# Second layer of a two-layer trunk computed for its 256 returned rows only, its 16 meta tokens kept as keys and values

### Which function is being tuned?

```python
D_MODEL, SEQ, DEPTH, N_META, CHUNK = 1024, 256, 2, 16, 64
N_HEADS, QK_NOPE, QK_ROPE, V_HEAD = 16, 64, 32, 64
Q_LORA, KV_LORA = 384, 256
D_FF, N_EXPERTS, TOP_K, D_FF_EXPERT = 2816, 8, 2, 3584
...
def rmsnorm(x, g):
    xf = x.astype(jnp.float32)
    y = xf * lax.rsqrt(jnp.mean(xf * xf, axis=-1, keepdims=True) + NORM_EPS)
    return (y * g.astype(jnp.float32)).astype(x.dtype)

def chunk_ids(pos):
    return jnp.where(pos < N_META, 0, 1 + (pos - N_META) // CHUNK)
...
def shared_latent_kv(x, g_src, w_down, g_latent, w_up, cos, sin):
    bsz, t, _ = x.shape
    hs = rmsnorm(x, g_src)
    ckv = hs @ w_down
    c_lat = rmsnorm(ckv[..., :KV_LORA], g_latent)
    k_pe = rope(ckv[..., KV_LORA:], cos, sin)
    kv = (c_lat @ w_up).reshape(bsz, t, N_HEADS, QK_NOPE + V_HEAD)
    return kv[..., :QK_NOPE], k_pe, kv[..., QK_NOPE:]

def mla_mixer(h, k_nope, k_pe, v, w_dq, g_q, w_uq, w_o, cos, sin, cid):
    bsz, t, _ = h.shape
    c_q = rmsnorm(h @ w_dq, g_q)
    q = (c_q @ w_uq).reshape(bsz, t, N_HEADS, QK_NOPE + QK_ROPE)
    q_nope = q[..., :QK_NOPE]
    q_pe = rope(q[..., QK_NOPE:], cos[:, None, :], sin[:, None, :])
    n_blk = -(-t // Q_BLOCK)
    tp = n_blk * Q_BLOCK
    pad = ((0, 0), (0, tp - t), (0, 0), (0, 0))
    qn_b = jnp.pad(q_nope, pad).reshape(bsz, n_blk, Q_BLOCK, N_HEADS, QK_NOPE).transpose(1, 0, 2, 3, 4)
    qp_b = jnp.pad(q_pe, pad).reshape(bsz, n_blk, Q_BLOCK, N_HEADS, QK_ROPE).transpose(1, 0, 2, 3, 4)
    cid_q = chunk_ids(jnp.arange(tp)).reshape(n_blk, Q_BLOCK)

    def attend(args):
        qn, qp, cq = args
        s = (jnp.einsum('bqhd,bkhd->bhqk', qn, k_nope, preferred_element_type=jnp.float32)
             + jnp.einsum('bqhr,bkr->bhqk', qp, k_pe, preferred_element_type=jnp.float32)) * ATTN_SCALE
        mask = cid[None, :] <= cq[:, None]
        p = jax.nn.softmax(jnp.where(mask, s, MASK_VALUE), axis=-1).astype(v.dtype)
        return jnp.einsum('bhqk,bkhd->bqhd', p, v)

    o = lax.map(attend, (qn_b, qp_b, cid_q))
    o = o.transpose(1, 0, 2, 3, 4).reshape(bsz, tp, N_HEADS * V_HEAD)[:, :t]
    return o @ w_o

def swiglu(h, w1, w3, w2):
    return (jax.nn.silu(h @ w1) * (h @ w3)) @ w2

def moe_swiglu(h, w_router, w1, w3, w2):
    logits = (h @ w_router).astype(jnp.float32)
    top_v, top_i = lax.top_k(logits, TOP_K)
    gates = jax.nn.softmax(top_v, axis=-1)
    dense_gate = jnp.sum(jax.nn.one_hot(top_i, N_EXPERTS, dtype=jnp.float32) * gates[..., None], axis=-2)
    out = jnp.zeros(h.shape, jnp.float32)
    for e in range(N_EXPERTS):
        y = swiglu(h, w1[e], w3[e], w2[e]).astype(jnp.float32)
        out = out + dense_gate[..., e:e + 1] * y
    return out.astype(h.dtype)
...
def reference(x, meta_tokens, norm_mix, norm_ffn, norm_final, rnn_w_in, rnn_conv_w, rnn_conv_b,
              rnn_w_a, rnn_b_a, rnn_w_i, rnn_b_i, rnn_lambda, rnn_w_out, kv_norm_src, kv_w_down,
              kv_latent_norm, kv_w_up, q_w_down, q_latent_norm, q_w_up, attn_w_out,
              ffn_w1, ffn_w3, ffn_w2, moe_router, moe_w1, moe_w3, moe_w2):
    bsz = x.shape[0]
    meta = jnp.broadcast_to(meta_tokens.astype(x.dtype)[None], (bsz, N_META, x.shape[-1]))
    h = jnp.concatenate([meta, x], axis=1)
    t = h.shape[1]
    pos = jnp.arange(t)
    cid = chunk_ids(pos)
...
    k_nope = k_pe = v = None
    for layer in range(DEPTH):
        hn = rmsnorm(h, norm_mix[layer])
        if layer < N_A_LAYERS:
            a = layer
            h = h + recurrent_mixer(hn, rnn_w_in[a], rnn_conv_w[a], rnn_conv_b[a], rnn_w_a[a], rnn_b_a[a],
                                    rnn_w_i[a], rnn_b_i[a], rnn_lambda[a], rnn_w_out[a])
        else:
            b = layer - N_A_LAYERS
            if b == 0:
                k_nope, k_pe, v = shared_latent_kv(h, kv_norm_src, kv_w_down, kv_latent_norm, kv_w_up, cos, sin)
                hn = rmsnorm(h, norm_mix[layer])
            h = h + mla_mixer(hn, k_nope, k_pe, v, q_w_down[b], q_latent_norm[b], q_w_up[b],
                              attn_w_out[b], cos, sin, cid)
        hf = rmsnorm(h, norm_ffn[layer])
        if layer % 2 == 0:
            e = layer // 2
            h = h + swiglu(hf, ffn_w1[e], ffn_w3[e], ffn_w2[e])
        else:
            m = layer // 2
            h = h + moe_swiglu(hf, moe_router[m], moe_w1[m], moe_w3[m], moe_w2[m])
    h = rmsnorm(h, norm_final)
    return h[:, N_META:]
```

### What was edited?

The second layer's query side uses 256 tokens (columns 16 to 271 of `h`) in two tiles of 128; the key side keeps all 272, now cut as 128, 16 and 128. The third tile leaves the scores, the softmax, the token rows, the router, the routing, the gather, the scatter and the final norm, and `prob2` goes. The buffers of the query side get narrower. First layer, latent keys and values, and the experts' own products are as before. The diff is cut to its core; lines "..." stand for repeats of the same replacement.

```diff
+T2 = SEQ
+OUT_COLS = slice(N_META, T)
+OUT_TILES = [(0, 128), (128, 128)]
+NO = len(OUT_TILES)
+KEY_TILES = [(0, 128), (128, 16), (144, 128)]
...
-PASSES = -(-T // P)
+PASSES = -(-T2 // P)
...
-        latent_q = slot6.sb("latent_q", [P, KQ, T])
+        latent_q = slot6.sb("latent_q", [P, KQ, T2])
...
         v_sb = probs_r.sb("v_sb", [P, 2, NT, 4 * VH])
-        prob0 = probs_r.sb("prob0", [P, 3, 256])
-        probT = probs_r.sb("probT", [P, 2, T + 208])
-        probT2 = probs_r.sb("probT2", [P, 2, 80])
+        prob0 = probs_r.sb("prob0", [P, 3, KEYS_OF_FIRST])
+        probT = probs_r.sb("probT", [P, 2, 3 * P])
+        probT2 = probs_r.sb("probT2", [P, 2, 2 * P])
         assert probs_r.at <= b_at + 2 * 4 * KD * T
...
-        prob2 = probs_n.sb("prob2", [P, 3, T])
...
-        hf = tokens_r.sb("hf", [P, 3, NT, D], BF16)
+        hf = tokens_r.sb("hf", [P, 3, NO, D], BF16)
...
+        pickT = after.sb("pickT", [P, T2], F32R)
...
-        def two_products(pe, slot, banks2, xh, xl, block_ready):
+        def two_products(pe, slot, banks2, xh, xl, block_ready, n=T):
...
+        def norm_scale(dve, tag, n, src, gain, hi, lo, cols=slice(0, T), rs=None):
+
+            rs = cols if rs is None else rs
...
-            return (B[2 * b][:, 0:KEYS_OF_FIRST], B[2 * b + 1][:, 0:T], B[2 * b][0:16, 160:160 + T])[t]
-
-        def rope(dve, bank, dsts, link):
-
-            dve.tensor_tensor(rope_a[NOPE:QH, :], bank[NOPE:QH, 0:T], const[NOPE:QH, C_ROPE:C_ROPE + T], ALU.mult)
-            link(dve.tensor_tensor(rope_b[NOPE:QH, :], bank[QH:P, 0:T], const[QH:P, C_ROPE:C_ROPE + T], ALU.mult))
+            return (B[2 * b][:, 0:KEYS_OF_FIRST], B[2 * b + 1][:, 0:T])[t]
+
+        def rope(dve, bank, dsts, link, t0=0):
+
+            n, at = T - t0, slice(C_ROPE + t0, C_ROPE + T)
+            dve.tensor_tensor(rope_a[NOPE:QH, 0:n], bank[NOPE:QH, 0:n], const[NOPE:QH, at], ALU.mult)
+            link(dve.tensor_tensor(rope_b[NOPE:QH, 0:n], bank[QH:P, 0:n], const[QH:P, at], ALU.mult))
             for dst in dsts:
-                last = dve.tensor_tensor(dst, rope_a[NOPE:QH, :], rope_b[NOPE:QH, :], ALU.add)
+                last = dve.tensor_tensor(dst, rope_a[NOPE:QH, 0:n], rope_b[NOPE:QH, 0:n], ALU.add)
...
             for k in range(KD):
-                for t, (_, rows) in enumerate(TOKEN_TILES):
+                for t, (_, rows) in enumerate(OUT_TILES):
                     for n in range(3):
                         last = pe.matmul((G0, G1)[k // 4][:, (k % 4) * P:(k % 4 + 1) * P],
                                          hf[0:rows, n, t, k * P:(k + 1) * P], pick[0:rows, t, :],
-                                         start=t + n == 0, stop=t + n == NT + 1)
+                                         start=t + n == 0, stop=t + n == NO + 1)
             last.then_inc(S("gathered"), 1)
 
...
                 pe.wait_ge(S("y_ready"), 2 * m + (n + 1))
-                for t, (t0, rows) in enumerate(TOKEN_TILES):
-                    i = NT * n + t
+                for t, (t0, rows) in enumerate(OUT_TILES):
+                    i = NO * n + t
                     if i >= len(SCATTER):
 
-                        pe.wait_ge(S("acc_added"), 2 * NT * m + (i - len(SCATTER) + 2))
+                        pe.wait_ge(S("acc_added"), 2 * NO * m + (i - len(SCATTER) + 2))
                     bank = SCATTER[i % len(SCATTER)]
                     pe.matmul(bank[0:rows, :], pickT[:, t0:t0 + rows], y_hi[:, HALVES[n]], start=True, stop=False)
                     pe.matmul(bank[0:rows, :], pickT[:, t0:t0 + rows], y_lo[:, HALVES[n]], start=False,
...
-            pool.wait_ge(S("w_used"), U_H)
-            pool.memset(prob0[:, :, :], 0.0).then_inc(S("prob0_cleared"), 1)
             for j in range(HEADS):
                 pool.wait_ge(S("p_inv_ready"), j + 1)
                 b = j % 2
                 r = j % 3
-                pool.tensor_scalar(prob0[:, r, 0:KEYS_OF_FIRST], prob0[:, r, 0:KEYS_OF_FIRST],
-                                   p_inv[:, b, 0:1], None, ALU.mult)
-                pool.tensor_scalar(prob2[0:16, r, :], prob2[0:16, r, :], p_inv[0:16, b, 2:3], None,
+                pool.tensor_scalar(prob0[:, r, :], prob0[:, r, :], p_inv[:, b, 0:1], None,
                                    ALU.mult).then_inc(S("prob_ready"), 1)
...
-            norm_hi(act, "n2b", KD, b_hi)
+            norm_hi(act, "n2b", KD, b_hi, OUT_COLS)
...
-                    act.activation(probT[:, b, :], B[6][:, 0:T + 208], ACT.Copy)
-                    act.activation(probT2[0:16, b, :], B[7][0:16, T:T + 80], ACT.Copy).then_inc(S("probT_ready"), 1)
+                    act.activation(probT[:, b, :], B[6][:, 0:3 * P], ACT.Copy)
+                    act.activation(probT2[0:16, b, :], B[7][0:16, T2:T2 + 2 * P], ACT.Copy).then_inc(S("probT_ready"), 1)
                 if 2 <= s < HEADS + 2:
                     j, b = s - 2, s % 2
                     act.wait_ge(S("bias_ready"), j + 1)
-                    if j == 0:
-                        act.wait_ge(S("prob0_cleared"), 1)
                     if j >= 3:
 
                         act.wait_ge(S("p_transposed"), j - 2)
                     r = j % 3
-                    for t, (_, rows) in enumerate(TOKEN_TILES):
-                        dst = (prob0[:, r, 0:KEYS_OF_FIRST], prob1[:, r, :], prob2[0:rows, r, :])[t]
-                        last = act.activation(dst, scores(b, t), ACT.Exp, bias=bias_e[0:rows, b, t:t + 1],
-                                              scale=SCALE, accum_out=p_sum[0:rows, b, t:t + 1])
+                    for t in range(NO):
+                        dst = (prob0[:, r, :], prob1[:, r, :])[t]
+                        last = act.activation(dst, scores(b, t), ACT.Exp, bias=bias_e[:, b, t:t + 1],
+                                              scale=SCALE, accum_out=p_sum[:, b, t:t + 1])
                     last.then_inc(S("exp_done"), 1)
...
-            residual_scalar(act, "n3", "ao_added", U_AO, 1)
-            norm_std(act, "n3", KD, B[7])
-
-            for i in range(2 * NT):
-                t, rows = i // 2, TOKEN_TILES[i // 2][1]
+            residual_scalar(act, "n3", "ao_added", U_AO, 1, OUT_COLS)
+            norm_std(act, "n3", KD, B[7], T2)
+
+            for i in range(2 * NO):
+                t, rows = i // 2, OUT_TILES[i // 2][1]
                 act.wait_ge(S("h_rows"), i + 1)
                 act.activation(acc[0:rows, t, HALVES[i % 2]], B[i][0:rows, :], ACT.Copy).then_inc(S("acc_set"), 1)
 
...
-                dve.tensor_copy(v_sb[:, g % 2, 0:2, :], B[4].rearrange("p (t n) -> p t n", t=2))
-                dve.tensor_copy(v_sb[0:16, g % 2, 2, :], B[5][0:16, 0:256]).then_inc(S("v_ready"), 1)
+                dve.tensor_copy(v_sb[:, g % 2, 0:3:2, :], B[4].rearrange("p (t n) -> p t n", t=2))
+                dve.tensor_copy(v_sb[0:16, g % 2, 1, :], B[5][0:16, 0:256]).then_inc(S("v_ready"), 1)
...
-                    for t, (_, rows) in enumerate(TOKEN_TILES):
-                        last = dve.tensor_reduce(n_max[0:rows, b, t:t + 1], scores(b, t), AX.X, ALU.max)
+                    for t in range(NO):
+                        last = dve.tensor_reduce(n_max[:, b, t:t + 1], scores(b, t), AX.X, ALU.max)
                     link(last)
                     if j >= 2:
                         dve.wait_ge(S("exp_done"), j - 1)
-                    dve.tensor_scalar(bias_e[:, b, 0:NT], n_max[:, b, 0:NT], -SCALE, None,
+                    dve.tensor_scalar(bias_e[:, b, 0:NO], n_max[:, b, 0:NO], -SCALE, None,
...
-            link(dve.memset(logit[:, :, :], 0.0))
             dve.wait_ge(S("logits_psum"), 1)
-            dve.tensor_copy(logit[:, 0:2, :], B[6][:, 0:16].rearrange("p (t e) -> p t e", t=2))
-            link(dve.tensor_copy(logit[0:16, 2, :], B[6][0:16, 16:24]))
-            four = [P, NT, N_EXPERTS, N_EXPERTS]
+            link(dve.tensor_copy(logit[:, :, :], B[6][:, 0:16].rearrange("p (t e) -> p t e", t=2)))
+            four = [P, NO, N_EXPERTS, N_EXPERTS]
...
-                last = product(pe, U_Q % 2, 3072, 8, P * n, B[3 + n], b_hi, b_lo)
+                last = product(pe, U_Q % 2, 3072, 8, P * n, B[3 + n], b_hi, b_lo, cols=OUT_COLS)
...
-                        for t, (t0, rows) in enumerate(TOKEN_TILES):
-                            o = (B[4][0:rows, 0:256], B[4][0:rows, 256:512], B[5][0:rows, 0:256])[t]
+                        for t, (t0, rows) in enumerate(KEY_TILES):
+                            o = (B[4][0:rows, 0:256], B[5][0:rows, 0:256], B[4][0:rows, 256:512])[t]
...
-                        last = three(pe, B[5][:, 0:T], qh[:, k, c0:c0 + P], ql[:, k, c0:c0 + P], cq_hi[:, k, :],
+                        last = three(pe, B[5][:, 0:T2], qh[:, k, c0:c0 + P], ql[:, k, c0:c0 + P], cq_hi[:, k, :],
                                      cq_lo[:, k, :], k == 0, k == KQ - 1)
...
-                    o = B[7][o0:o0 + VH, 0:T]
-                    pe.matmul(o, v_sb[:, g, 0, c0:c0 + VH], probT[:, b, 0:T], start=True, stop=False)
```

(56 more changed lines are left out.)

135 lines of the change are left out of this document (66 added, 69 removed).

### What did one profiled run look like?

How to read it: one execution, slowest core, us unless ns; L and a number is a source line. 1 busy time by engine, 2 the same in 40 slices (tenths; PEclk the granted TensorE clock), 3 DMA queues, 4 the chain that set the end, 5 groups by cost and what they waited for, 6 DMA issues and landing times.

```text
span 1634.0 us, 23720 instructions
## 1 busy us (share of the span) xinstructions
PE 1540.5 (94%) x8413; PEld 1273.5 (78%) x8413; DVE 1245.3 (76%) x1507; ACT 1039.6 (64%) x1353; POOL 41.7 (3%) x56
## 2 busy tenths in 40 slices
PE   6888999987999799999999999999999999999995
PEld 5788999985667688778878878878877877887883
DVE  5775555466652688888888889888889888898985
ACT  4664554443543577777767767768767776776773
POOL 0300000001220000000000000000000000000000
PEclk9999999998997699999999999999999999999998
DMA  5433556453120199979979979979998997997990
GB/s 149 147 131 120 177 173 203 161 176 109 45 78 26 65 332 364 359 273 370 361 267 367 369 258 378 362 262 366 363 343 302 366 365 265 374 362 274 363 335 27
DMA packets 208718, 416.09 MB, mean 255 GB/s; under 512 B 7581, under 2 KB 63498, under 8 KB 208666
## 3 DMA queue, kind: packets, MB, share of 16 engines
q1 hardware_dynamic: 207280, 414.67, 71.3%
q10 hardware_dynamic: 1386, 0.74, 0.2%
HBM read 414.33 MB, written 1.05 MB: 254 GB/s over the span
## 4 chain that ended last, share of the span: by engine, by line
PE 87%; DVE 6%; ACT 3%; issue 2%; DMA 1%; DVEq 0%; SPq 0%; ACTq 0%
PE bank L671 19%; PE bank L673 19%; PE bank L672 19%; PE bank L394 6%; PE bank L395 6%; PE bank L396 6%; PE bank L587 3%; PE bank L1534 2%; PE bank L606 1%; PE bank L431 1%; PE bank L619 1%; PE bank L1518 1%; DVE w_lo L374 1%; PE bank L620 1%; DVE normed L452 1%
## 5 line engine op out<-in xcount | busy, mean ns | idle before, releaser
L570 DVE TENSOR_TENSOR m_lo<-m_raw,m_hi 128x1024 fp32r<-128x1024 f32 x672 | 791.0, 1220 | 111.1 <-ACT m_hi L564 110.7
L564 ACT ACTIVATE m_hi<-m_raw 128x1024 fp32r<-128x1024 f32 x672 | 674.2, 1053 | 241.8 <-PE bank L673 241.8
L671 PE MATMUL bank<-m_hi,xe_hi 128*128 128x512 f32 x896 | 359.1, 401 | 1.4 <-DVE xe_lo L730 1.3
L673 PE MATMUL bank<-m_hi,xe_lo 128*128 128x512 f32 x896 | 354.3, 395 | 0.0
L672 PE MATMUL bank<-m_lo,xe_hi 128*128 128x512 f32 x896 | 354.1, 395 | 0.0
L394 PE MATMUL bank<-a_hi,w_hi 128*128 128x272 f32 x632 | 186.8, 296 | 22.1 <-DVE a_lo L456 12.1
L671 PEld LDWEIGHTS bank<-m_hi,xe_hi 128*128 128x128 f32 x896 | 169.3, 189 | 42.2 <-issue 4.8
L673 PEld LDWEIGHTS bank<-m_hi,xe_lo 128*128 128x128 f32 x896 | 169.0, 189 | 39.9
L672 PEld LDWEIGHTS bank<-m_lo,xe_hi 128*128 128x128 f32 x896 | 169.3, 189 | 37.9
L374 DVE TENSOR_TENSOR w_lo<-raw,w_hi 128x1024 fp32r<-128x1024 f32 (+5 forms) x115 | 136.2, 1226 | 75.3 <-ACT w_hi L366 73.8
L366 ACT ACTIVATE w_hi<-raw 128x1024 fp32r<-128x1024 f32 (+5 forms) x115 | 115.6, 1055 | 116.2 <-PE bank L396 116.2
(11 more groups left out here) (240 smaller groups left out, 1552.4 us busy)
## 6 DMA issues: line engine op xcount, KB each, us to landing
m_raw<-in_moe_w SPq DMA_DIRECT2D x336, 1024.0 KB, 5.2
raw<-in_ffn_w SPq DMA_DIRECT2D x22, 1024.0 KB, 5.2
raw<-in_ffn_w SPq DMA_DIRECT2D x8, 1408.0 KB, 6.1
raw<-in_rnn_w_in SPq DMA_DIRECT2D x8, 1024.0 KB, 5.5
raw<-in_rnn_w_out SPq DMA_DIRECT2D x4, 1024.0 KB, 4.8
raw<-in_attn_w_out SPq DMA_DIRECT2D x4, 1024.0 KB, 4.9
raw<-in_q_w_up SPq DMA_DIRECT2D x4, 576.0 KB, 5.6
raw<-in_kv_w_up SPq DMA_DIRECT2D x4, 512.0 KB, 4.4
```

The costliest lines, as they stand in the source:

```text
L564: act.activation(m_hi[:, u % SPLIT, cols], m_raw[:, u % RAW, cols], ACT.Copy).then_inc(S("m_hi_ready"), 1)
L570: dve.tensor_tensor(m_lo[:, u % SPLIT, cols], m_raw[:, u % RAW, cols], m_hi[:, u % SPLIT, cols].bitcast(F32), ALU.subtract).then_inc(S("m_ ...
L671: pe.matmul(o, xh, wh, start=first, stop=False)
L673: return pe.matmul(o, xl, wh, start=False, stop=last)
```

### How long did it take before?

| what | value |
| --- | --- |
| time before, median | 1635.41 us |
| span of the profiled execution | 1634.0 us |
| PE (TensorE) busy | 1540.5 us, 94% |
| VectorE busy | 1245.3 us, 76% |
| ScalarE busy | 1039.6 us, 64% |
| the chain of waits that ended last | PE 87%, VectorE 6%, ScalarE 3%, DMA 1% |
| idle of ScalarE before the splits `m_hi`, by releaser | 241.8 us, PE |
| PE busy, granted clock, 520 to 540 us | 18.16 of 20 us, 1.00 |
| PE busy, granted clock, 540 to 560 us | 12.97 of 20 us, 0.65 |
| PE busy, granted clock, DMA rate, 620 to 640 us | 20.00 of 20 us, 1.00, 370 GB/s |
| the same, 700 to 720 us | 19.97 of 20 us, 1.00, 213 GB/s |

### What was expected?

The prediction took TensorE (PE) to bound the kernel where the change acts, and summed 20 + 13 + 9 + 2 + 4 = 48 us, from 1635 to about 1588 us, with a range of 1576 to 1602 us.

### Did it help?

Faster: a run takes 4.1% less time than it did.

The changed kernel takes 1568.15 us, the median of 4 runs (1564.78 to 1571.13), against 1635.22 us before. The ratio is 0.9587, with a 95% interval of 0.9575 to 0.9598: 67 us faster. The forecast was 1588 us with a range of 1576 to 1602 us.

The account below looks back on a forecast made before the run.

Parts of the forecast that it names:

- PE bounds the kernel and DMA follows: Where the change acts, TensorE sets the pace (87% of the chain of waits); DMA pauses at expert borders, so can follow.
- The gather and scatter between two experts: Between experts, 24 of 72 gather matmuls and 4 of 12 scatter matmuls go: 1.9 + 1.0 us, seven times, 20 us.
- the first gather: In the routing stretch, at half the clock, it loses a third of 9.5 us, 3.1 us.
- A head of attention: Scores, transposes, weighted sum and query projection together give net 0.8 us a head, sixteen times: 13 us.
- The transposes: In each head three of eight go, about 0.4 us; even a 16-column one costs nearly what a 128-column one does.
- The scores: In each head one of three score matmuls, of 272 columns, goes: 0.5 us less.
- The weighted sum: In each head it has 640 columns for 560: 0.1 us more.
- The clock: In attention, the granted clock, half in parts of 484 to 575 us, may stay low longer, making the gain less.
- The routing stretch and the end: Router, first gather, transposes, rank products and split rounds give 9 us; final scatter products, additions, square and scaling 4 us.
- narrower projections and norms: Projections and norms over fewer tokens give 2 us.
- The router's products: In the routing stretch the router loses 8 of 24 products, 1.6 us of 4.8.
- the strongest way to slower: Lighter PE work halves the clock for some 100 us more of attention and routing, costing about 50 us: 1640 us; slower 0.015.

### Why the forecast had the right sign and too small a gain

**The main cause of the outcome: PE bounds the kernel, and leaving out the 16-token tile took from it that tile's products and the changes of height around them, about 0.1 us each, which the forecast had not seen.** The height is the number of rows of the block that a product holds stationary. The kernel went from 1635.22 to 1568.15 us because PE lost the third tile's products and with them most of the places where that block goes from 128 rows to 16 or 64 and back; two are left in each head, around the 16-row product of the weighted sum. The numbers that show it: with the tile's gather products only padded with zeros from 16 to 128 rows, nothing left out, the kernel before fell from 1636.27 to 1620.46 us and a gather of 72 products from 5.68 to 4.03 us. With the same products ordered so that the height changes half as often, the gather took 4.87 us and the kernel 1628.88 us. With a head's transposes sorted by height, eight took 0.98 us instead of 1.42 us and the kernel 1627.07 us. Of the 3.0 us that a gather lost by the change, 1.65 us are thus the changes of height and 1.34 us the products' own time. An estimate for the whole: 14 us in the gathers (the padding's gain between two profiled executions) and 12 us in the transposes (16 heads, 7 changes each, 0.11 us), some 26 of the 67 us.

**That PE bounds the kernel and DMA follows: right.** After the change PE is 87% of the chain of waits as before and DMA 1%, and ScalarE's idle time before its splits of the experts' weights (229.9 us) is all put down to PE. The stretch of the first expert stayed at 123 us (123.5 and 123.1).

**The gather and scatter between two experts, put at 2.9 us less, seven times: this is the step that failed, the term was mis-sized.** It was 4.57 us (9.61 to 5.04). The forecast divided 5.68 us by 72 products, got 0.079 us, and took away 24 of these: 1.9 us. But the 48 full-height products that stay take 2.7 us, or 0.056 us each; the 24 short ones took the other 3.0 us, 0.12 us each, of which 0.056 is their own and the rest their share of the eight changes there and back (about 0.2 us each time). The trace of the kernel before held this already: 0.056 us from one product to the next of its height, 0.15 us at a change. The one-hot transposes and gate products behind the gather, which have 16-row members too, went from 0.72 to 0.27 us and were not in the sum at all. The scatter was 1.1 us less where 1.0 was forecast: its third tile shortens the columns of the stationary block (128*16), not its rows. All seven borders together give 32 us instead of 20. With the experts' part done alone on the kernel before, the time was 1594.25 us: 42 us less, where the forecast's terms for the first gather, the seven borders, and the last scatter and additions come to about 25.

**A head of attention, put at 0.8 us less: mis-sized in the same way.** A step at full clock went from 6.12 to 4.76 us, 1.36 us less. The transposes gave 0.95 us and not 0.4: the forecast read their near equal distances as a fixed price of any small transpose, but five full-height ones take 0.47 us, 0.1 us each, and the 16- and 64-row ones had been dear through the changes. The scores gave 0.65 us (0.5 forecast): the product that went was no lower than its neighbours but 16 columns wide; it took twice 0.23 us, and it and the transpose behind it each started about 0.1 us late. Why is not shown. The weighted sum took 0.28 us more (0.1 forecast), since its 16-row product now runs over 256 columns.

The Trainium skill, page "TensorE: Matmul & The Clock Gate", the table of the section "Why this matters for your kernels", says that a single product with K=32 (32 stationary rows) takes the time of one with K=128. The reordered gather agrees so far: inside a group of short products the starts are 0.056 us apart, as among tall ones. In a mixed stream it does not hold here: 0.12 us for a 16-row product against 0.056 us for a full-height one. The same page, in Part 3 ("The mechanism"), says that a weight load is pulled ahead of running products if its row group does not conflict or if it goes to the background weight buffer. In the trace of the kernel before, the load of the second full-height transpose ran under the first one's product (0.06 us after its start), while the load of the 16-row block behind them began 0.20 us after the last product's start, together with its own product.

**The clock: named as a risk, it helped.** At the end of attention, where PE waits about 0.8 us before each weighted sum for ScalarE's copy of the probabilities, the granted clock falls to its lower level of 1.2 GHz (0.5). Windows of the kernel before (us; then PE busy, weight loads, VectorE, ScalarE, GpSimd, granted clock, DMA share, GB/s):

```profile
480.00:490.00 10.00, 9.23 (x34) 4.42 (x32) 3.92 (x13) 2.44 (x10) 3.32 (x4) 0.73 0.64 210
490.00:500.00 10.00, 8.47 (x29) 4.25 (x28) 4.27 (x8) 4.92 (x13) 1.75 (x2) 0.50 0.00 0
500.00:510.00 10.00, 9.23 (x41) 7.05 (x42) 0.44 (x1) 1.07 (x3) 0.00 (x0) 0.58 0.32 107
```

The windows of the same stretch after the change:

```profile
470.00:480.00 10.00, 7.88 (x26) 2.88 (x24) 3.40 (x5) 4.19 (x9) 0.81 (x1) 0.68 0.45 138
480.00:490.00 10.00, 10.00 (x69) 9.48 (x69) 1.92 (x4) 2.21 (x3) 0.00 (x0) 0.81 0.02 5
```

Twice the missing clock times 10 us, summed, is the time at the lower level: 24 us before, 10 us after. The last four steps of attention took 23.1 us and now 16.1 us. About 4 us of these 7 is work that went, at the full clock's price; an estimate of about 3 us is left for the clock. No run held the clock apart, but with the transposes only sorted, and no product fewer, the time at the lower level fell to 10 us as well, and these four steps took 17.0 us, some 4 us less than the sorting itself explains. In the routing stretch the time at the lower level fell from 27 us (granted clock 0.61 from 540 to 575 us) to 17 us (0.72 from 510 to 540 us); what that gave was not separated.

**The routing stretch and the end, put at 9 and 4 us: near in the sum, in part by luck.** From the last weighted sum to the first expert product, output projection included, it was 9.9 us less, where 9 us and a part of 2 us for narrower projections and norms were forecast. Two terms missed in opposite directions. The first gather went from 9.4 to 4.8 us, 4.7 us less where a third, 3.1 us, was forecast. The router's products went from 4.81 to 3.99 us, 0.8 us less where 1.6 was forecast: those of the third tile, 16 columns wide, had started only 0.03 us apart. PE's wait for the routing on VectorE, from 4.3 to 2.0 us, was no term by itself. The end, behind the last border, was 4.4 us less; there one squaring (1.0 us) and one scaling (1.2 us) are gone.

**The sum.** 67 us were measured and 48 forecast. By the run with the experts' part alone some 17 us of the missing 19 lie in that part; by the two traces, whose spans differ by 71 us, it is 14 us there and 9 in attention, of which some 3 us are the clock's. Single executions differ by some 3 us even in stretches with the same code, so the split between the two is not known more finely. The range of 1576 to 1602 us was built around the mis-sized terms; the strongest way to slower, a longer stay at half the clock, did not occur.

### What carries over to other kernels?

Where a ragged tile goes, don't price it by the average of its group: find in the trace what the full-size products take among themselves (here 48 in 2.7 us) and give the rest of the time to the short ones, for in this gather a short product, in groups of three between tall ones, cost twice a tall one. The average can miss the other way too: the router's narrow products cost less than their share. If the tile has to stay, padding its stationary rows to 128 with zeros won 16 us here, and ordering products by height won 7 us in the gathers and 9 us in the transposes (a part of it through the clock), with no less work. A row computed and never returned can cost more than its share, so ask of each stage which rows the output needs.

### What did the runs show of the hardware that was not expected?

- A change of the stationary block's height costs PE about 0.1 us at the full clock, in bf16 gathers (0.81 us for 8 changes fewer) and in float32 transposes (0.44 us for 4 fewer).
- A full-height 128x128 float32 transpose took 0.11 us behind another; behind a 16-row one of 128 columns in the mixed order it was 0.16 us or more until the next began: less work for more time.
- A stationary block with fewer columns (128*16, in the scatter) had no such price: 0.23 us, like its 128*128 neighbours. But in the scores one of 101*16 behind 101*128 started 0.32 us after the product before it instead of 0.23. What makes the difference is open.
- Less work on PE did not lengthen its time at the lower clock: in the tail of attention it fell from 24 to 10 us, and to 10 us also with the transposes only sorted.
